# Order of the first gathers, tokens as stationary operand, and a deeper weight ring in a hybrid-layer step

## What was changed

Three parts. GpSimd's first gathers take turns with the differences of the first two units, where before all three gathers came first and the second unit's differences behind a fourth gather; ScalarE makes a unit's exponentials behind both casts of a step, where it made them between the two. In the prompt's steps the tokens of both groups, 128 columns, become the stationary operand and the 256 columns of weights move, in 6 matmuls where there were 12; the sums then lie with tokens on the partitions, are copied to SBUF and turned back by two transposes for each of keys and values. The down projection's ring has six pairs where it had four, is filled from SyncE's queue, while GpSimd's takes over the partial sums and residuals, and three pairs instead of one are split behind the new quarter's second half of activations.

```diff
@@ -1102,7 +1103,7 @@
-        wd_in = [consts_sb["soft"][f"p6_wd_in{i}"] for i in range(4)]
+        wd_in = [consts_sb["soft"][f"p6_wd_in{i}"] for i in range(NS_W)]
...
@@ -1140,12 +1141,6 @@
-            def residual_in(i):
-                c, t = i // NT, i % NT
-                if i >= 3:
-                    sp.wait_ge(part_out[i % 3], 16 * (i // 3))
-                sp.dma_start(yc[0:rows_of(t), i % 3, :], scratch["x1"][t * P:t * P + rows_of(t), c * QW:(c + 1) * QW]).then_inc(x1_in[i % 3], 16)
...
-            sp.wait_ge(v_ready, NF + 2)
-            for i in range(3):
-                residual_in(i)
-            sp.wait_ge(a_ready, NF + 1)
-            sp.dma_start(normf, io["norm_f"].rearrange("(a n) -> a n", a=1).to_broadcast([P, D])).then_inc(nf_in, 16)
-            for i in range(3 * NT):
-                c, t = i // NT, i % NT
-                sp.wait_ge(y_ready, i + 1)
-                sp.dma_start(scratch["y_part"][t * P:t * P + rows_of(t), c * QW:(c + 1) * QW], yc[0:rows_of(t), i % 3, :]).then_inc(part_out[i % 3], 16)
-                if i == 7:
-                    sp.wait_ge(t_kept, 6)
-                    sp.dma_start(io["cv_p"][0, 0], small_tail[0:2, :]).then_inc(t_out, 16)
-                    sp.dma_start(io["cv_s"][0].rearrange("b t f -> (b t) f"), small_tail[2:18, :]).then_inc(t_out, 16)
-                if 1 <= i and i + 2 < 3 * NT:
-                    residual_in(i + 2)
+            w = io["w_down"][0].rearrange("(f p) n -> p f n", p=P)
+            sp.wait_ge(wL_ready, 2 * NF + 2)
+            for n in range(NQ * NGR):
+                c, g = n // NGR, n % NGR
+                if n >= NS_W:
+                    sp.wait_ge(wdL_ready, n - NS_W + 1)
+                sp.dma_start(wraw[:, n % NS_W], w[:, 2 * g:2 * g + 2, c * QW:(c + 1) * QW]).then_inc(wd_in[n % NS_W], 16)
...
@@ -1184,13 +1171,27 @@
-            w = io["w_down"][0].rearrange("(f p) n -> p f n", p=P)
-            pool.wait_ge(wL_ready, 2 * NF + 2)
-            for n in range(NQ * NGR):
-                c, g = n // NGR, n % NGR
-                if n >= 4:
-                    pool.wait_ge(wdL_ready, n - 3)
-                pool.dma_start(wraw[:, n % 4], w[:, 2 * g:2 * g + 2, c * QW:(c + 1) * QW]).then_inc(wd_in[n % 4], 16)
+            def residual_in(i):
+                c, t = i // NT, i % NT
+                if i >= 3:
+                    pool.wait_ge(part_out[i % 3], 16 * (i // 3))
+                pool.dma_start(yc[0:rows_of(t), i % 3, :], scratch["x1"][t * P:t * P + rows_of(t), c * QW:(c + 1) * QW]).then_inc(x1_in[i % 3], 16)
+
+            pool.wait_ge(v_ready, NF + 2)
+            for i in range(3):
+                residual_in(i)
+            pool.wait_ge(a_ready, NF + 1)
+            pool.dma_start(normf, io["norm_f"].rearrange("(a n) -> a n", a=1).to_broadcast([P, D])).then_inc(nf_in, 16)
+            for i in range(3 * NT):
+                c, t = i // NT, i % NT
+                pool.wait_ge(y_ready, i + 1)
+                pool.dma_start(scratch["y_part"][t * P:t * P + rows_of(t), c * QW:(c + 1) * QW], yc[0:rows_of(t), i % 3, :]).then_inc(part_out[i % 3], 16)
+                if i == 7:
+                    pool.wait_ge(t_kept, 6)
+                    pool.dma_start(io["cv_p"][0, 0], small_tail[0:2, :]).then_inc(t_out, 16)
+                    pool.dma_start(io["cv_s"][0].rearrange("b t f -> (b t) f"), small_tail[2:18, :]).then_inc(t_out, 16)
+                if 1 <= i and i + 2 < 3 * NT:
+                    residual_in(i + 2)
...
@@ -1231,8 +1232,8 @@
-                act.wait_ge(wd_in[n % 4], 16 * (n // 4 + 1))
-                nc.scalar.copy(wdH[:, 2 * g:2 * g + 2, :], wraw[:, n % 4]).then_inc(wdH_ready, 1)
+                act.wait_ge(wd_in[n % NS_W], 16 * (n // NS_W + 1))
+                nc.scalar.copy(wdH[:, 2 * g:2 * g + 2, :], wraw[:, n % NS_W]).then_inc(wdH_ready, 1)
...
@@ -1271,14 +1272,15 @@
                 if i >= 1:
                     high_a(i, 1)
                 if i >= 1 and t == 0:
-                    high_w(c, NGR - 1)
+                    for g in range(8, NGR):
+                        high_w(c, g)
                 if refill:
                     for g in range(5):
                         high_w(c + 1, g)
                 if i + 1 < LASTD:
                     high_a(i + 1, 0)
                 if refill:
-                    for g in range(5, NGR - 1):
+                    for g in range(5, 8):
                         high_w(c + 1, g)
...
@@ -1870,6 +1873,7 @@
+        prow = sb("prow", [P, 2, 256])
...
@@ -1935,8 +1940,10 @@
         def turned(X2, u, s, k, g, a):
+            if u == DB:
+                return X2[DK * a:DK * a + DK, s % 2, k].rearrange("p g n -> p (g n)")[:, NCP * g:NCP * g + NCP]
             dst = X2[DK * a:DK * a + DK, s % 2, k, g, :]
-            return dst[:, 0:256].rearrange("p (h c) -> p h c", h=2) if u < DB else dst[:, 0:NCP]
+            return dst[:, 0:256].rearrange("p (h c) -> p h c", h=2)
...
@@ -2019,17 +2026,17 @@
-            for j in range(3):
-                gather(j)
+            gather(0)
             pool.wait_ge(hc_in, 64)
             differences(0)
+            gather(1)
+            differences(1)
+            gather(2)
             for at in range(LAST):
                 if at % 2 == 0:
                     if at // 2 + 3 < TILES:
                         gather(at // 2 + 3)
-                    if at == 0:
-                        differences(1)
-                    else:
+                    if at >= 2:
                         scaled(at // 2 - 1)
                 elif (at + 3) // 2 < NN:
                     differences((at + 3) // 2)
...
@@ -2163,9 +2170,18 @@
                     act.wait_ge(bias_kept, 1)
                 else:
                     act.wait_ge(c_ready, 2 * (u - 1) + k + 1)
-                r = 256 if u < DB else NCP
+                if u == DB:
+                    nc.scalar.copy(prow[:, k, :], ph[2 * k][:, 0:256]).then_inc(rows_kept, 1)
+                    return
                 for m in range(2):
-                    last = nc.scalar.activation(hs[:, k, m, :, 0:r], ph[2 * k + m][:].rearrange("p (g n) -> p g n", g=NG)[:, :, 0:r],
+                    last = nc.scalar.activation(hs[:, k, m, :, :], ph[2 * k + m][:].rearrange("p (g n) -> p g n", g=NG),
+                                                ACT.Silu, bias=bias[:, 2 * k + m:2 * k + m + 1])
+                last.then_inc(hs_ready, 1)
+
+            def hidden_prompt(k):
+                act.wait_ge(rows_turned, k + 1)
+                for m in range(2):
+                    last = nc.scalar.activation(hs[:, k, m, :, 0:NCP], ph[2 * k + 1][:, P * m:P * m + P].rearrange("p (g n) -> p g n", g=NG),
                                                 ACT.Silu, bias=bias[:, 2 * k + m:2 * k + m + 1])
                 last.then_inc(hs_ready, 1)
...
@@ -2203,10 +2219,12 @@
                         high_parts(at + 1, k)
                     if s == NS - 1:
                         hidden(u, k)
-                    if k == 0 and at % 2 == 0 and at // 2 + 1 < NN:
-                        exponentials(at // 2 + 1)
+                if at % 2 == 0 and at // 2 + 1 < NN:
+                    exponentials(at // 2 + 1)
                 if at % 2 == 1:
                     squares(at // 2)
+            for k in range(2):
+                hidden_prompt(k)
...
@@ -2374,13 +2392,22 @@
                 pe.wait_ge(l_ready, 2 * at + k + 1)
                 if u >= 1 and s == 0:
                     pe.wait_ge(hs_ready, 2 * (u - 1) + k + 1)
-                for m in range(2):
+                for m in range(2 if u < DB else 1):
                     out = ph[2 * k + m][:].rearrange("p (g n) -> p g n", g=NG)
                     for q in range(2):
                         for part, (w, x) in enumerate(((w1H, XTH), (w1L, XTH), (w1H, XTL))):
-                            last = nc.tensor.matmul(out[:, :, 0:n], w[:, k, q, s, m * P:(m + 1) * P], x[:, s % 2, k, :, q:q + n],
-                                                    start=(s + q + part == 0), stop=(s == NS - 1 and q == 1 and part == 2))
+                            flags = {"start": s + q + part == 0, "stop": s == NS - 1 and q == 1 and part == 2}
+                            if u < DB:
+                                last = nc.tensor.matmul(out[:, :, 0:n], w[:, k, q, s, m * P:(m + 1) * P], x[:, s % 2, k, :, q:q + n], **flags)
+                            else:
+                                last = nc.tensor.matmul(ph[2 * k][:, 0:256], x[:, s % 2, k].rearrange("p g n -> p (g n)")[:, q:q + P], w[:, k, q, s, :], **flags)
                 last.then_inc(mm_ready, 1)
+
+            def turn_prompt(k):
+                pe.wait_ge(rows_kept, k + 1)
+                for m in range(2):
+                    last = nc.tensor.transpose(ph[2 * k + 1][:, P * m:P * m + P], prow[:, k, P * m:P * m + P], ident[:])
+                last.then_inc(rows_turned, 1)
...
@@ -2515,6 +2542,8 @@
                         outputs(n)
                     else:
```

(14 more changed lines are left out.)

## The computation

```python
def compress_rows(rows, pe, w1, w2):          # for keys and for values
    ch = rows[:, :n_chunks * CMP_STRIDE].reshape(B, n_chunks, CMP_STRIDE, G, D)
    proj = jnp.einsum('bnsgd,psdh->pbngh', ch, w1)       # 2 parts, 16 rows, 64 dims, 256 hidden
    h = proj[0, :, 0:n_blk] + bias[0]
    for p in range(1, CMP_PARTS):
        h = h + proj[p, :, p:p + n_blk] + bias[p]
    return jnp.einsum('bngh,hd->bngd', jax.nn.silu(h), w2)
...
    u = h @ w_gate                                       # conv_ffn
...
    y = (jax.nn.gelu(c) * (h @ w_val)) @ w_down          # 1056 tokens, 2816 to 1024
...
    y_prompt, y_sample = rmsnorm(hp, norm_f), rmsnorm(hs, norm_f)
```

## Baseline

| | |
|---|---|
| time, median of 3 runs | 2730.16 us (2724.57 to 2731.58) |
| the profiled execution's own time | 2726.61 us |
| its span | 2724.0 us |
| mean granted TensorE clock | 0.935 of full speed |
| TensorE matmul busy | 2363.2 us, 87% |
| VectorE busy | 1310.9 us, 48% |
| ScalarE busy | 914.2 us, 34% |
| GpSimd busy | 515.1 us, 19% |
| compression's projections, first to last start | 417.7 to 1137.5 us |
| down projection's matmuls, first to last start | 2402.0 to 2717.8 us |

### Its profile

How to read it: one execution, slowest core, us unless ns; L and a number is a source line. 1 busy time by engine, 2 the same in 40 slices (tenths; PEclk the granted TensorE clock), 3 DMA queues, 4 the chain that set the end, 5 groups by cost and what they waited for, 6 DMA issues and landing times. The chain is left out here.

```text
span 2724.0 us, 40310 instructions
## 1 busy us (share of the span) xinstructions
PE 2363.2 (87%) x16000; PEld 2079.2 (76%) x16000; DVE 1310.9 (48%) x2999; ACT 914.2 (34%) x1828; POOL 515.1 (19%) x867
## 2 busy tenths in 40 slices
PE   2999987999999999758388787486999999989999
PEld 2999975767767767637376665375999999989998
DVE  6113125766766767332267575343333333344445
ACT  2114113444434444121156465211222222233334
POOL 0000012323323332100047575100000000011100
PEclk9999998999999999578679999798999999999999
DMA  3115534645545551174400000421111111122223
GB/s 97 47 47 178 220 117 162 218 147 163 176 146 166 178 165 48 70 201 155 99 22 8 7 8 7 150 86 52 47 46 46 46 46 46 46 70 72 69 65 116
DMA packets 211178, 262.59 MB, mean 96 GB/s; under 512 B 33734, under 2 KB 176934, under 8 KB 201638
## 3 DMA queue, kind: packets, MB, share of 16 engines
q1 hardware_dynamic: 190060, 134.42, 16.8%
q0 software_dynamic: 20960, 126.04, 13.1%
HBM read 202.24 MB, written 65.05 MB: 98 GB/s over the span
## 5 line engine op out<-in xcount | busy, mean ns | idle before, releaser
L1425 PE MATMUL f<-hH,wH 128*128 128x352 f32 x1056 | 341.4, 323 | 7.1 <-DVE wL L1304 7.1
L1425 PE MATMUL f<-hL,wH 128*128 128x352 f32 x1056 | 339.0, 321 | 0.0
L1425 PE MATMUL f<-hH,wL 128*128 128x352 f32 x1056 | 338.7, 321 | 0.0
L2185 ACT CAST a_XTH<-cpt 64x256 fp32r<-64x256 f32 (+1 forms) x576 | 201.6, 350 | 293.2 <-PE cpt L2368 281.5
L2290 DVE TENSOR_TENSOR a_XTL<-cpt,a_XTH 64x256 fp32r<-64x256 f32 (+1 forms) x576 | 230.2, 400 | 56.2 <-ACT a_XTH L2185 47.9
L1440 PE MATMUL f<-wdH,aH 128*128 128x256 f32 (+1 forms) x792 | 229.4, 290 | 21.8 <-DVE aL L1356 14.1
L2381 PE MATMUL cph<-a_XTH,a_w1H 128*128 128x512 f32 (+1 forms) x576 | 241.6, 419 | 0.0
L2381 PE MATMUL cph<-a_XTL,a_w1H 128*128 128x512 f32 (+1 forms) x576 | 229.2, 398 | 0.0
L2381 PE MATMUL cph<-a_XTH,a_w1L 128*128 128x512 f32 (+1 forms) x576 | 229.2, 398 | 0.0
L1440 PE MATMUL f<-wdL,aH 128*128 128x256 f32 (+1 forms) x792 | 227.8, 288 | 0.0
L1440 PE MATMUL f<-wdH,aL 128*128 128x256 f32 (+1 forms) x792 | 227.7, 287 | 0.0
(11 more groups left out here) (406 smaller groups left out, 5400.5 us busy)
## 6 DMA issues: line engine op xcount, KB each, us to landing
v_s<-a_X SPq DMA_DIRECT2D x32, 512.0 KB, 6.3
a_V<-v_s POOLq DMA_DIRECT2D x8, 2048.0 KB, 8.3
raw<-in_w_in POOLq DMA_DIRECT2D x12, 1024.0 KB, 6.6
raw<-in_w_gate SPq DMA_DIRECT2D x22, 512.0 KB, 3.7
raw<-in_w_val SPq DMA_DIRECT2D x22, 512.0 KB, 3.7
wraw<-in_w_down POOLq DMA_DIRECT2D x44, 256.0 KB, 3.5
z_tok<-stage SPq DMA_DIRECT2D x48, 128.0 KB, 3.1
a_akq<-hq SPq DMA_DIRECT2D x32, 192.0 KB, 5.4
```

Of the source, the lines that this page charges most:

```text
L1425: last = nc.tensor.matmul(bank[3 * a + n][:, 0:w], wp[:, a, k, :], hp[:, k, c0:c0 + w], start=(k + part == 0), stop=(k == KD - 1 and part ...
L2185: nc.scalar.copy(turned(XTH, u, s, k, g, a), split(bank(at, k)[:], u, k, g, a)).then_inc(h_ready, 1)
```

## On the chip

New time over old: 0.9795, so faster.

The changed kernel takes 2670.35 us (median of 8 runs, 2666.32 to 2674.37) against 2726.67 us for the kernel before beside it (8 runs): a ratio of 0.9795, 95% interval 0.9781 to 0.9808. It is 56 us faster, 23 us under the 2693 us of the forecast and 6 us outside its range. The profiled spans are 2724.0 and 2666.1 us, 57.9 us apart.

| stretch, us | before | after | saved |
|---|---|---|---|
| up to the first projection of the compression | 417.7 | 415.0 | 2.7 |
| from there to the first projection of the prompt | 655.3 | 645.2 | 10.1 |
| the prompt's projections, first to last start | 64.5 | 41.9 | 22.6 |
| from there to the FFN's first matmul | 755.4 | 759.7 | -4.3 |
| FFN before the down projection | 509.1 | 509.2 | -0.1 |

What follows compares the result with a forecast made beforehand. TensorE was taken to bound the kernel at all three places, with barriers passing each stage's saving to the end. Terms 8 + 14 + 15 = 37 us gave 2693 us, 8 times in 10 between 2676 and 2712.

Steps and rivals of the forecast that it cites:

- The first term: Start of the compression: GpSimd's differences made first remove ScalarE's 13.4 us wait; 8 us saved, perhaps 2 more.
- The other two: Prompt: 14 us from 96 of 192 projection matmuls removed; down projection: 15 us, about 5 at each change of quarter.
- 2 for turning the sums back: Prompt: the copy, two pairs of transposes and the later SiLU add about 2 us at the end.
- 4 more because VectorE would be the next limit: Prompt: VectorE, busy 24.08 of 40 us, becomes the next limit, about 36 us of the 60 us stretch.
- The way to a slower kernel: Prompt and down projection: VectorE paces the prompt, turning back adds 4 us, late adds stall 27 tiles; 2740 us, chance 0.02.

## Review

### Why the prediction was wrong in size

The forecast was 2693 us, a saving of 37 us from 2730 us: 8 at the start of the compression, 14 in the prompt's steps, 15 in the down projection. The kernel takes 2670 us. The first term was right. The other two were too small, 14 for 22.6 and 15 for 27.0 us. In the prompt's steps the mechanism was wrong as well: the matmuls were priced at the clock of the kernel before, and the change moved that clock. In the down projection the mechanism was right; what the dips of the clock cost was seen, but not given back, and the first quarter was left out.

**Start of the compression: right.** It was forecast that putting GpSimd's differences of the second unit ahead of the later gathers removes ScalarE's wait of 13.4 us and TensorE's idle time of 7.7 us behind it, 8 us and perhaps 2 more. The wait is gone, and the stretch from the first projection to the prompt's first became 10.1 us shorter; over all kernels measured it is 645.2 to 648.8 us in the five with this part and 654.4 to 655.3 us in the three without it. The part also moves ScalarE's exponentials behind both casts of a step, and no run separates the two.

**The prompt's steps: the term was 14 us, and 22.6 us were measured.** The step that failed took half of the matmuls away at the 0.21 us that each took at a clock of 0.50, 20 us, and left everything else TensorE does there, the transposes and the scan's products, at that clock. The clock rose to 0.88. That the clock and not the count of matmuls is the main cause was shown by moving 256 columns instead of 128 in each of the 12 matmuls of a projection in the kernel before, twice the work at the same count: the mean clock of these steps was 0.96 where it had been 0.57, a matmul started every 0.12 us instead of 0.21, the steps shrank from 64.5 to 46.0 us, and the kernel took 2709.3 us instead of 2729.6. So 18.5 us go with the clock, and with the fewer matmuls the steps take 42.8 us (the prompt's part alone in the kernel before), 3.2 us less. What fewer matmuls would save at a clock that stays at 0.50 was not measured. That the 20 us lie near the 22.6 measured is luck: they are the price of another mechanism.
From these 20 us the forecast took 2 for turning the sums back and 4 more because VectorE would be the next limit; neither came. The next stage begins 9.8 us behind the last projection before and after; SyncE's last wait there is for the write of the scan's state, and the turning is done by then. VectorE is busy 34.9 of the 42 us, near the 36 us forecast, but the steps did not stop at the 48 us or so that the term implies. VectorE is now the busiest engine there, with TensorE's 34.1 us close to it and 8.0 us of TensorE's waits on VectorE; that it is what limits these steps no run shows.
The Trainium skill (TensorE: Matmul & The Clock Gate, Part 1) says that activity releases the throttle and idling brings it back. The fall agrees: before it, from 1076 to 1080 us, TensorE was busy 2.43 of 4 us. The release does not: the clock stayed at 0.50 from 1082 to 1120 us while the profile shows TensorE busy all of that time. Here the measurement decides; the row of busy time alone does not say whether the clock will come back.

**The down projection: the term was 15 us, and 27.0 us were measured.** The rows gave 7 to 8 us lost at each of three changes of quarter, about 5 of them idle time and 2 to 3 the dip of the clock. The step that failed gave back 5 of each, the idle time, gave no reason why the clock's share should stay lost, and put the first quarter at nothing. In fact nothing is left at the changes: 169 to 171 matmuls start in 20 us where 97 to 113 did, which is 21.8 us (56 to 72 missing ones at 0.118 us, three times). Idle time is 14.8 us of that (TensorE busy 14.84, 15.14 and 15.20 of 20 us), which is the 15 that was forecast; the other 7.0 us are what clocks of 0.83, 0.91 and 0.91 over 20 us leave out. The first quarter gives another 4.1 us, 3.1 of them idle time (160 instead of 125 matmuls in the first 20 us and the 6 us ahead of them), and about 1 us is not placed.
Over the whole stage TensorE's idle time fell by 17.9 of the 27.0 us (from 21.7 us to the 3.8 us that stay at the first tile). Which part of the edit did it was settled by undoing: four pairs alone cost 8.4 us, 3.3 of it in the first quarter, the old order of splits alone 3.6 us, both together 24.7 us, and the exchange of queues, with six pairs and the new order kept, 0.6 us. At a change of quarter either one keeps the idle time at 1.8 us or less, and the clock at 1.00. Left out together, they bring back 15.1 us of idle time and 9.6 us beside it.
The Trainium skill (DMA: Bandwidth & Descriptors, Issuing engine by pattern) calls the hardware queues (SyncE's here) generally faster than GpSimd's. That does not show in this case: the weights' loads landed in a median of 3.8 us from either queue behind a ring of six, and in 3.5 us from GpSimd's and 3.3 or 3.7 us from SyncE's behind a ring of four.

**The way to a slower kernel did not come.** It was that VectorE's pair sums already pace the prompt, and that residuals and partial sums from GpSimd's queue land too late. The first half is refuted by the steps, which shrank by a third. The second: with all three parts in, no wait of TensorE for the adds shows in the down projection, and exchanging the queues back changed 289 us by 0.6 us.

### What to carry to other kernels

Where the granted clock is 0.50 in a stretch, ask first what the change may do to it, since a clock that rises also speeds up all the work that was not touched; here more columns behind each weight load did that in one stage, and closing about 5 us of idle time at each change of quarter in another. Where a row shows a stall with a dip of the clock behind it, count everything that the stretch falls short of an undisturbed one (matmuls started, times their usual distance): here all of it came back when the stall went, not the idle time alone. Before a cost is added at the end of a stage, look for what the stage's barrier waits for: work that ends before it costs nothing. And two cures of one wait do not add up: to price one, undo it alone and together with the other.

### What the runs showed of the hardware that was not expected

- TensorE stayed at a granted clock of 0.50 for about 55 us of the kernel before (1080 to 1134.5 us) while the profile showed it busy 54.1 of 55 us, without a gap from 1080 to 1120 us. The projections among its work moved 128 columns. With 256 columns at the same number of matmuls and weight loads the clock fell as well, and was back at 1.00 by 1082 us.
- A matmul with 128 columns and its weight load started every 0.11 us at 1.00 and 0.21 us at 0.50; one with 256 columns every 0.12 us at 1.00 and 0.21 us at 0.50. The second half of the columns was nearly free at either clock.
- Idle times of 1.5 us (ring of four alone) and 1.8 us (old order alone) in a stretch of 28 us left the clock at 1.00; 4.0 us in a stretch of the same length (both undone) went with 0.88.
